# A two-layer streaming trunk on one core: the middle stage opened like a feed-forward, tiles moved around h, column sums inside the last product

## The chip, the cores and the metric

The kernel runs on one core of a Trainium2 chip. The engines are named as the profile names them: PE (TensorE, matmuls; PEld its weight loads), DVE (VectorE), ACT (ScalarE), POOL (GpSimd) and SP (SyncE, which only issues transfers here). The metric is the time of one execution on the device, in microseconds (us).

## The reference

Two sequences go through the same two layers: a prompt of 512 positions and a sample of 32, in all 544 columns. `mod` stands for nine vectors that each layer computes from a condition per sequence.

```python
def layer(x, c, ...):
    mod = (silu(c) @ w_ada + b_ada).reshape(B, N_MOD, 1, D)
    h = rmsnorm(x, norm_g[0]) * (1 + mod[:, 1]) + mod[:, 0]
    x = x + 0.5 * mod[:, 2] * swiglu(h, w_up1, w_down1)
    h = rmsnorm(x, norm_g[1]) * (1 + mod[:, 4]) + mod[:, 3]
    z = h @ w_in                       # pool | q | k | v | g | two gates
    pool_y = pool_mix(z_pool)          # trailing means over 2, 4, 8, 16 positions, a map per group
    y = retention(rope(z_q), rope(z_k), z_v, ret_state)
    ret_y = silu(z_g) * group_norm(y) * ret_gn
    merged = sigmoid(gate0) * (pool_y @ w_pool_out) + sigmoid(gate1) * (ret_y @ w_ret_out)
    x = x + mod[:, 5] * (merged @ w_o)
    h = rmsnorm(x, norm_g[2]) * (1 + mod[:, 7]) + mod[:, 6]
    x = x + 0.5 * mod[:, 8] * swiglu(h, w_up2, w_down2)
```

The width D is 1024, the feed-forward's inner width 2816, everything is float32. After two layers a last normalization gives y; states and the last 15 pool rows are outputs too.

## The kernel before

**Layout.** Activations lie transposed: the feature is the partition, 1024 features are KD = 8 tiles of 128 partitions, and the 544 columns are the free axis. All work is cut into two halves of HT = 272 columns. A float32 product is made of three matmuls on rounded operands: each operand is split into a high and a low part (h_hi and h_lo, u_hi and u_lo, m_hi and m_lo, w_hi and w_lo), and the products high by high, low by high and high by low are added up in PSUM. So each contraction step of 128 is three matmuls of 128x128 by 272 columns (`product`, L501; `unit_half` with follow, L526).

**Stages.** Each layer runs feed-forward, middle stage, feed-forward. Between them stands a turn (`turn`), which makes the next normalized input h from x. A stage's products come in units: a unit is one weight buffer of 2048 columns, split into high and low part. ACT rounds the high part (`split`, L924), DVE subtracts for the low part (L1253). There are two weight buffers, and SP fills a raw buffer when the split before last is done. Results land in four PSUM banks `acc`, as two pairs; pair p is handed over by the counters acc_ready[p] (PE to the others) and acc_free[p] (back).

**A feed-forward's end.** The second half of its inner width ends in eight products of 33 matmuls per column half (L501 with u). For each, DVE adds the result to x (`update_x`, L1420), ACT squares the new x (`square`, L936), POOL adds the squares up (L424). In the last product PE finishes column half 0, hands it over, and runs the column sums: a matmul with a matrix of ones over the added squares, for both halves, and one over the last square of half 0 (`column_sum`, L622), for which DVE must first update x for half 0 (`half_x`, L1380) and ACT square that. Then PE runs the 33 matmuls of half 1.

**The turn.** ACT takes the root of the sum (`norm_root`, L943), DVE the reciprocal (L1335), and then h is made tile by tile: DVE scales x (L1342), ACT rounds h_hi (`round_h`, L953), and the low part is subtracted by DVE for even tiles (L1364) and by POOL for odd ones (L414), for which ACT first adds the shift (L959). Eight tiles of column half 0 come first, then eight of half 1. PE follows the tiles as they come.

**The openings.** A feed-forward opens with four unit halves in this order: unit 0 of column half 0, unit 1 of half 0, unit 0 of half 1, unit 1 of half 1. The first and the third follow h tile by tile; unit 1's weights are split inside the turn (ACT's `split(1)` behind tile 5, DVE's `split_second`, L1389 and L1391, in two pieces). Between the h tiles ACT and DVE also evict the first result (Silu on ACT, L1015; the product and its two parts on DVE, L1443). The middle stage opens with the pool unit alone, both halves following h; the first q/k unit comes after that, its weights split amid the second half of h.

**The middle stage's order** is the table MID, written by hand: each engine walks through it and does its own share of each step. The steps of the opening are the pool unit ("pool", 0): three small fills of pf by DVE, then copies of the result into pf by ACT (L1108 to L1113); "w": a split; ("qk", 0): for each half ACT copies the result with its two partition halves swapped (L1090, L1091) into tmp, DVE rotates it into q and k (L1560 to L1566) and frees the pair; ("tail", 0): four transposes of the last pool rows on PE and copies by ACT; then "w" and the next units.

**SBUF.** Tiles are laid out in the order in which they are declared: x, h_hi, h_lo, raw, w_hi, w_lo, constants, small tiles, tmp, rstd, acted, prod, and behind them a region that the stages use in turn (u_hi, u_lo and others in a feed-forward; q, k, v, pf, m_hi, m_lo and others in the middle). A row of 544 float32 is 2,176 bytes of a partition.

Of the kernel before, what the change touches and what calls it, by code (L numbers as in the profile page):

```python
# [65 lines left out]
MID = (("pool", 0), ("w", 0), ("qk", 0), ("tail", 0), ("w", 1), ("win", 0), ("qk", 1), ("sc", 0), ("w", 0), ("win", 1),  # L66
# [14 lines left out]
for step_ in MID:  # L81
    if step_[0] in ("qk", "v", "pool", "map", "g"):
        SLOTS[step_] = len(SLOTS) % 2
# [30 lines left out]
def trunk_kernel(nc, x_prompt, x_sample, c_prompt, c_sample, cache_pool, state_ret, w_ada, b_ada,  # L114
# [4 lines left out]
    with ctx:  # L119
# [8 lines left out]
        h_hi, h_lo = sb("h_hi", [KD, T], F32R), sb("h_lo", [KD, T], F32R)  # L128
# [17 lines left out]
        prod = sb("prod", [2, 2, HT])  # L146

# [151 lines left out]
        def _(sp):  # L299
# [47 lines left out]
            def layer_loads(layer):  # L347
# [12 lines left out]
                for kind, n in MID:  # L360
                    slot = SLOTS.get((kind, n))
                    if kind == "qk":
# [113 lines left out]
        def _(pe):  # L476
# [17 lines left out]
            def product(out, ws, xs, nk, ready=None):  # L494


                for kk in range(nk):
                    if ready is not None and kk in (0, nk - 1):
                        pe.wait_ge(u_ready, ready + (2 * kk if kk else 2 * nk - 4))
# [111 lines left out]
            def column_sum(part, *hfs):  # L611

                src = (sq_sum, square_of(KD - 1))[part]
                if part == 0:
# [36 lines left out]

            def ffn(todo):
                for half in range(2):
                    place = half * (2 * HK + KD) - 4
                    for n in range(HK):
                        if half == 0 and n == 0:
                            begin_unit()
                            unit_half(0, 0, 0, follow=True)
                            pe.wait_ge(second_begun, seconds.at(1))
                            seconds.step()  # L660
                            unit_half(1, 0, 1, second=True)
                            unit_half(0, 1, 0, follow=True)
# [6 lines left out]
                    for n in range(KD):  # L669
# [78 lines left out]
            def middle():  # L748
                for kind, n in MID:
                    slot = SLOTS.get((kind, n))  # L750
                    if (kind, n) == MID[0]:
                        begin_unit()
                        seconds.step()
                        unit_half(slot, 0, 0, follow=True)
                        unit_half(slot, 1, 1, follow=True)
                    elif kind in ("qk", "g", "pool"):
                        block_unit(slot, between=INNER.get((kind, n)))
                    if kind == "pool":
                        pf_full = pair1.at(1)
                    elif kind == "tail":  # L760
                        tails.step()
                        pe.wait_ge(acc_free[1], pf_full)
# [130 lines left out]
        def _(act):  # L893
# [73 lines left out]
            def turn(s, first=False):  # L967
# [44 lines left out]
            def ffn(s, last_stage):  # L1012
# [3 lines left out]
                for half in range(2):  # L1016
# [18 lines left out]
                    for n in range(KD - half):  # L1035
                        down_steps(n, n % 2, half == 1)
# [45 lines left out]

# [650 lines left out]
```

## Time and profile before

| | us |
|---|---|
| median of 3 runs | 2470.28 (2469.05 to 2470.87) |
| the profiled execution | 2468.64 |
| its span | 2466.5 |
| PE busy in the span | 2400.9 |
| DVE busy | 1428.8 |
| ACT busy | 661.4 |
| POOL busy | 230.3 |

The span runs from the first to the last instruction of the one execution that the profile records. Matmuls overlap: one lasts 0.29 us, and the next starts before it ends, so PE's busy time says that something was on it, not how fast it went. Idle time in a row is given in brackets behind it, with the instruction that ended it.

### The profile page before, as it was taken

Reading aid. Unit: us, or ns where it says so; the run is one execution under the profiler, and the core shown is the slowest. Engines: PE = TensorE matmul, PEld = TensorE weight load, DVE = VectorE, ACT = ScalarE, POOL = GpSimd, SP = SyncE. Lnnn points to the kernel's source line nnn. Section 1 sums busy time; section 2 is a strip of 40 time slices with the busy share of each in tenths; the row PEclk is TensorE's granted clock in tenths of the full one; section 3 lists DMA queues with packets and bytes.
Section 4 is the critical chain, followed back from the end, with each engine's and each line's share of the span. In section 5 each row is a group of like instructions: output and inputs, shape, how many; then the busy total and the mean of one; then the engine's idle time right before and its main releaser. Section 6 shows DMA issues by size and latency. Waiting matters only on the chain.

```text
span 2466.5 us, 41665 instructions
## 1 busy us (share of the span) xinstructions
PE 2400.9 (97%) x18493; PEld 2330.7 (94%) x18493; DVE 1428.8 (58%) x2330; ACT 661.4 (27%) x918; POOL 230.3 (9%) x242
## 2 busy tenths in 40 slices
PE   7999999899999899999999999999999998999998
PEld 2999999899999899999989999998889998999997
DVE  2786885553744678673368778736454446333333
ACT  2321122433422422122242112124332224211222
POOL 1210110200100211000021101011010011000001
PEclk9999999999999999999999999999999999999999
DMA  8455563221223355552245455432122333223322
GB/s 271 133 167 159 166 178 99 85 71 42 82 86 86 94 166 158 156 145 75 76 124 171 149 165 178 133 108 69 41 68 78 95 95 86 81 71 111 90 64 68
DMA packets 401153, 279.95 MB, mean 114 GB/s; under 512 B 10090, under 2 KB 379218, under 8 KB 400846
## 3 DMA queue, kind: packets, MB, share of 16 engines
q1 hardware_dynamic: 379027, 204.73, 28.9%
q0 software_dynamic: 18432, 67.12, 8.4%
q10 hardware_dynamic: 3515, 5.45, 0.6%
q8 instruction: 145, 2.38, 0.4%
q14 instruction: 34, 0.28, 0.0%
HBM read 273.86 MB, written 3.40 MB: 112 GB/s over the span
## 4 chain that ended last, share of the span: by engine, by line
PE 91%; DVE 4%; ACT 3%; DMA 1%; issue 1%; SPq 0%; POOL 0%; DVEq 0%; ACTq 0%
PE acc L501 81%; PE acc L854 4%; DVE tmp L1342 1%; ACT h_hi L953 1%; DVE rstd L1335 1%; PE acc L526 1%; PE ps_sum L718 1%; ACT w_hi L924 1%; PE ps_sum L744 1%; DMA ada_raw<-in_w_ada 1%; ACT tmp L959 0%; PE ps_mod L582 0%; PE ps_mod L599 0%; PE ps_mod L725 0%; DVE h_lo L1364 0%
## 5 line engine op out<-in xcount | busy, mean ns | idle before, releaser
L501 PE MATMUL acc<-h_hi,w_hi 128*128 128x272 f32 x3632 | 1049.8, 289 | 0.3 <-ACT prod L1130 0.3
L501 PE MATMUL acc<-h_lo,w_hi 128*128 128x272 f32 x3632 | 1046.5, 288 | 0.0
L501 PE MATMUL acc<-h_hi,w_lo 128*128 128x272 f32 x3632 | 1045.2, 288 | 0.0
L501 PEld LDWEIGHTS acc<-h_hi,w_hi 128*128 128x128 f32 x3632 | 684.4, 188 | 1.9 <-issue 0.9
L501 PEld LDWEIGHTS acc<-h_lo,w_hi 128*128 128x128 f32 x3632 | 684.0, 188 | 0.4
L501 PEld LDWEIGHTS acc<-h_hi,w_lo 128*128 128x128 f32 x3632 | 682.8, 188 | 0.0
L1253 DVE TENSOR_TENSOR w_lo<-raw,w_hi 128x2048 fp32r<-128x2048 f32 (+3 forms) x218 | 413.9, 1899 | 269.1 <-ACT w_hi L924 267.8
L924 ACT ACTIVATE w_hi<-raw 128x2048 fp32r<-128x2048 f32 (+2 forms) x224 | 360.5, 1609 | 325.0 <-PE acc L501 216.4
L501 PE MATMUL acc<-u_lo,w_hi 128*128 128x272 f32 x1408 | 405.6, 288 | 0.0
L501 PE MATMUL acc<-u_hi,w_lo 128*128 128x272 f32 x1408 | 404.7, 287 | 0.0
L501 PE MATMUL acc<-u_hi,w_hi 128*128 128x272 f32 x1408 | 404.2, 287 | 0.0
L1275 DVE SCALAR_TENSOR_TENSOR ada_acc<-ada_raw,c_by,ada_acc 128x512 f32<-128x512 f32 x448 | 307.6, 746 | 0.3
L1015 ACT ACTIVATE acted<-acc 128x272 f32<-128x272 f32 x176 | 69.9, 397 | 790.9 <-PE acc L501 782.4
L501 PEld LDWEIGHTS acc<-u_hi,w_hi 128*128 128x128 f32 x1408 | 265.5, 189 | 0.2
L501 PEld LDWEIGHTS acc<-u_hi,w_lo 128*128 128x128 f32 x1408 | 265.0, 188 | 0.0
L501 PEld LDWEIGHTS acc<-u_lo,w_hi 128*128 128x128 f32 x1408 | 264.6, 188 | 0.2
L1443 DVE TENSOR_TENSOR prod<-acted,acc 128x272 f32<-128x272 f32 x176 | 76.8, 436 | 312.9 <-ACT acted L1015 306.2
L1420 DVE SCALAR_TENSOR_TENSOR x<-acc,coef,x 128x272 f32<-128x272 f32 (+2 forms) x270 | 93.1, 400 | 213.9 <-PE acc L501 183.3
L461 POOL DMA_DIRECT2D ada_raw<-in_w_ada x128 | 92.6, 724 | 726.2 <-DVE ada_acc L1275 713.5
L936 ACT ACTIVATE prod<-x 128x544 f32<-128x544 f32 (+1 forms) x62 | 37.7, 613 | 220.6 <-issue 113.3
L424 POOL TENSOR_TENSOR tmp<-prod 128x544 f32<-128x544 f32 x7 | 10.2, 1462 | 923.3 <-ACT prod L936 923.3
L526 PE MATMUL acc<-h_hi,w_hi 128*128 128x272 f32 x192 | 64.2, 334 | 24.5 <-DVE h_lo L1364 15.6
(201 smaller groups left out, 2423.8 us busy)
## 6 DMA issues: line engine op xcount, KB each, us to landing
raw<-in_w_up SPq DMA_DIRECT2D x176, 512.0 KB, 5.1
ada_raw<-in_w_ada POOLq DMA_DIRECT2D x128, 512.0 KB, 3.9
raw<-in_w_in SPq DMA_DIRECT2D x72, 512.0 KB, 4.6
raw<-in_w_down SPq DMA_DIRECT2D x64, 384.0 KB, 4.2
raw<-in_w_down SPq DMA_DIRECT2D x64, 320.0 KB, 3.4
raw<-in_w_o SPq DMA_DIRECT2D x32, 256.0 KB, 2.9
ada_raw<-in_w_ada SPq DMA_DIRECT2D x10, 512.0 KB, 6.4
raw<-in_w_pool_out SPq DMA_DIRECT2D x16, 256.0 KB, 2.8
```

The source lines that it names most:

```text
L461: pool.dma_start(ada_raw[slot][:, :, :], ada_source(l, c, kp)).then_inc(ada_landed[slot], 16)
L501: last = mm(out, ws(a, kk), xs(b, kk), start=(kk == 0 and n == 0), stop=(kk == nk - 1 and n == 2))
L526: last = mm(acc[:, 2 * bank + b, 0:HT], w[c][:, b, kk, :], (h_hi, h_lo)[d][:, kk, cols(hf)], start=(kk == 0 and n == 0), stop=(kk == KD - ...
L718: pe.matmul(ps_sum[:, 0, b * P:TP], v[:, b, own], masked[:, MASKED[b]:MASKED[b + 1]], start=(b == 0), stop=(b == JB - 1))
L854: last = mm(acc[:, 2 * b + hf, 0:HT], w[c][:, kk, b * P:(b + 1) * P], (m_hi, m_lo)[d][:, kk, cols(hf)], start=(kk == 0 and n == 0), stop=( ...
L924: act.activation(w_hi[p][:, 0:n], raw[p][:, 0:n], ACT.Copy).then_inc(w_rounded, 1)
L936: act.activation(square_of(n)[:, a:b], x[:, n, a:b], ACT.Square).then_inc(x_squared, 1)
L1015: act.activation(acted[:, p, 0, :], acc[:, 2 * p, 0:HT], ACT.Silu).then_inc(acted_ok, 1)
L1253: dve.tensor_tensor(w_lo[p][:, 0:n], raw[p][:, 0:n], f(w_hi[p][:, 0:n]), ALU.subtract).then_inc(w_split, 1)
L1275: last = dve.scalar_tensor_tensor(to[:, g, :], ada_raw[slot][:, e, :], by, to[:, g, :], ALU.mult, ALU.add)
L1420: last = dve.scalar_tensor_tensor(x[:, n, c:c + b - a], acc[:, 2 * p + hf, a:b], coef[:, s, 2, n, g:g + 1], x[:, n, c:c + b - a], ALU.mult ...
L1443: dve.tensor_tensor(prod[:, p, 0, :], acted[:, p, 0, :], acc[:, 2 * p + 1, 0:HT], ALU.mult).then_inc(acc_free[p], 1)
```

## The change

**Tiles moved.** Three unused tiles are declared around h: 40 float32 (160 bytes) ahead of h_hi, 32 (128 bytes) ahead of h_lo, 56 (224 bytes) behind it. Everything behind h moves by 512 bytes. A new tile `warm` of 256 bytes behind prod moves what lies behind it by 256 more.

**The middle stage's opening.** MID begins with a step "open" in place of ("pool", 0), ("w", 0) and ("qk", 0). PE does the feed-forward's four unit halves with the pool unit as unit 0 and the first q/k unit as unit 1. The q/k weights are therefore split inside the turn, as in a feed-forward. The swapped copy goes to `acted`, since `tmp` still holds scaled tiles of h.

**The column sums.** In the last product of a feed-forward's second half they stand inside column half 1: the sum over the added squares of half 0 ahead of contraction step 2, that over the last square of half 0 ahead of step 3, and that over the added squares of half 1 ahead of step 6. For the second-last row ACT does the split for the next stage before the square.

**The Silu table.** At the end of each turn into a feed-forward ACT runs a Silu on one column, so that its table is loaded there.

```diff
-MID = (("pool", 0), ("w", 0), ("qk", 0), ("tail", 0), ("w", 1), ("win", 0), ("qk", 1), ("sc", 0), ("w", 0), ("win", 1),
+MID = (("open", 0), ("tail", 0), ("w", 1), ("win", 0), ("qk", 1), ("sc", 0), ("w", 0), ("win", 1),
...
-        h_hi, h_lo = sb("h_hi", [KD, T], F32R), sb("h_lo", [KD, T], F32R)
+        sb("before_h_hi", [40])
+        h_hi = sb("h_hi", [KD, T], F32R)
+        sb("before_h_lo", [32])
+        h_lo = sb("h_lo", [KD, T], F32R)
+        sb("behind_h", [56])
...
+        warm = sb("warm", [64])
...
+            def open_stage():
+
+                begin_unit()
+                unit_half(0, 0, 0, follow=True)
+                pe.wait_ge(second_begun, seconds.at(1))
+                seconds.step()
+                unit_half(1, 0, 1, second=True)
+                unit_half(0, 1, 0, follow=True)
...
                             last = product(acc[:, 2 * (n % 2) + hf, 0:HT], lambda a, kk: w[a][:, kk, :],
                                            parts(u_hi, u_lo, hf), HK,
-                                           u_first + hf if n == 0 else None)
+                                           u_first + hf if n == 0 else None,
+                                           {2: lambda: column_sum(0, 0), 3: lambda: column_sum(1, 0),
+                                            6: lambda: column_sum(0, 1, again=True)}
+                                           if half and n == KD - 1 and hf else {})
                             if half and n == KD - 1 and hf == 0:
                                 done(1, last)
-                                column_sum(0, 0, 1)
-                                column_sum(1, 0)
...
-                    if (kind, n) == MID[0]:
-                        begin_unit()
-                        seconds.step()
-                        unit_half(slot, 0, 0, follow=True)
-                        unit_half(slot, 1, 1, follow=True)
+                    if kind == "open":
+                        open_stage()
+                        pf_full = 0, pair0.at(1)
+                        unit_half(1, 1, 1)
...
-                    if q == 5 and s != 1 and not first:
+                    if q == 5 and not first:
                         split(1)
                 if not first:
                     norm_root(1)
+                if s != 1:
+                    act.activation(warm[:, 0:1], eps, ACT.Silu)
...
+                        if half and n == KD - 2 and not last_stage:
+                            wait_group(0)
+                            split(0, SLOT)
+                            square(n, (acc_free[0], pair0.at(1)))
+                            continue
                         down_steps(n, n % 2, half == 1)
...
+                    if kind == "open":
+                        for later in range(KD, 2 * KD):
+                            round_h(1, later)
+                            if later == KD + 2:
+                                act.wait_ge(halo_ready, pf_t.at(1))
+                                pool_half(0, 0)
+                        swap(0, 1)
+                        pool_half(1, 0)
+                        split(0)
+                        swap(1, 1)
...
-                if s != 1 and before is not None:
+                if before is not None:
                     split_second()
...
+                    if kind == "open":
+                        halo(0)
+                        make_h(1, 1)
+                        pair0.step(2)
+                        if layer == 0:
+                            dve.wait_ge(const_in, 16)
+                        rope(0, 0, 1)
+                        split(0)
+                        rope(0, 1, 1)
```

`swap`, `pool_half`, `rope` and `halo` are the statements that stood in the "qk" and "pool" steps, now with the bank pair as an argument.

Three places in the order of the instructions. First PE at the end of layer 0's first feed-forward: u_hi and u_lo are the moving operands of the last product, ps_sum takes the column sums of tmp (the added squares) and prod (the last square). Before:

```order
L501 MATMUL acc<-u_hi,w_lo 128x272
L622 MATMUL ps_sum<-tmp,const 128x272 x2
L622 MATMUL ps_sum<-prod,const 128x272
L501 MATMUL acc<-u_hi,w_hi 128x272
L501 MATMUL acc<-u_lo,w_hi 128x272
```

After:

```order
L634 MATMUL ps_sum<-tmp,const 128x272
L511 MATMUL acc<-u_hi,w_hi 128x272
L511 MATMUL acc<-u_lo,w_hi 128x272
L511 MATMUL acc<-u_hi,w_lo 128x272
L634 MATMUL ps_sum<-prod,const 128x272
```

The sum over prod stood behind the first half's last matmul; now it stands behind the ninth matmul of the second half.

Second ACT at the same place, from the last two rows to the end of the turn's first half: prod takes squares, w_hi weight splits, rstd the root. Before:

```order
L936 ACTIVATE prod<-x 128x544
L924 ACTIVATE w_hi<-raw 128x2048
L936 ACTIVATE prod<-x 128x272
L943 ACTIVATE rstd<-ps_sum,const 128x272
L953 ACTIVATE h_hi<-tmp,coef 128x272 x2
```

After:

```order
L940 ACTIVATE w_hi<-raw 128x2048
L952 ACTIVATE prod<-x 128x544
L952 ACTIVATE prod<-x 128x272
L959 ACTIVATE rstd<-ps_sum,const 128x272
L969 ACTIVATE h_hi<-tmp,coef 128x272 x2
```

The weight split has moved ahead of the square of the second-last row.

Third DVE between the two halves of h in the turn into the middle stage, and at the stage's opening: w_lo of 1024 columns are the two pieces of the q/k split, pf the fills, acted or tmp the swapped copy. Before:

```order
L1364 SCALAR_TENSOR_TENSOR h_lo<-tmp,coef,h_hi 128x272
L1335 RECIPROCAL rstd<-rstd 128x272
L1342 SCALAR_TENSOR_TENSOR tmp<-x,coef,rstd 128x240
```

```order
L1364 SCALAR_TENSOR_TENSOR h_lo<-tmp,coef,h_hi 128x32
L1579 MEMSET pf 128x2x15
L1582 COPY pf<-cache_t 128x15 x2
L1253 TENSOR_TENSOR w_lo<-raw,w_hi 128x2048
L1560 SCALAR_TENSOR_TENSOR q<-acc,const 128x272
```

After:

```order
L1400 SCALAR_TENSOR_TENSOR h_lo<-tmp,coef,h_hi 128x272
L1425 TENSOR_TENSOR w_lo<-raw,w_hi 128x1024
L1427 TENSOR_TENSOR w_lo<-raw,w_hi 128x1024
L1371 RECIPROCAL rstd<-rstd 128x272
L1606 MEMSET pf 128x2x15
L1609 COPY pf<-cache_t 128x15 x2
L1378 SCALAR_TENSOR_TENSOR tmp<-x,coef,rstd 128x240
```

```order
L1400 SCALAR_TENSOR_TENSOR h_lo<-tmp,coef,h_hi 128x32
L1594 SCALAR_TENSOR_TENSOR q<-acc,const 128x272
L1596 SCALAR_TENSOR_TENSOR acted<-acted,const 128x272
L1594 SCALAR_TENSOR_TENSOR k<-acc,const 128x272
L1596 SCALAR_TENSOR_TENSOR acted<-acted,const 128x272
L1600 TENSOR_TENSOR q<-q,acted 128x272
L1600 TENSOR_TENSOR k<-k,acted 128x272
L1289 TENSOR_TENSOR w_lo<-raw,w_hi 128x2048
```

The q/k split and the fills now stand ahead of h's second half, and the first rotation ahead of the split for the unit after it.

## Rows read from the trace of the kernel before

**Rows 1.** The page: its head, its part 4 by engine, one group of part 5.

```profile
span 2466.5 us, 41665 instructions
...
PE 91%; DVE 4%; ACT 3%; DMA 1%; issue 1%; SPq 0%; POOL 0%; DVEq 0%; ACTq 0%
...
L501 PE MATMUL acc<-h_hi,w_hi 128*128 128x272 f32 x3632 | 1049.8, 289 | 0.3 <-ACT prod L1130 0.3
```

**Rows 2.** Waits of PE, whole span: waiter, releaser, us in total, times, longest.

```profile
PE acc L526 <- DVE h_lo L1364: 15.6, 10, 2.8
PE ps_sum L622 <- ACT prod L936: 7.7, 5, 2.3
```

**Rows 3.** Windows, PE: length, busy (count), granted clock; of u, h, m, L1's q/k.

```profile
2185.00:2245.00 60.00, 60.00 (x484) 1.00 0.33 96
2251.00:2379.00 128.00, 128.00 (x1023) 1.00 0.30 84
719.00:742.00 23.00, 23.00 (x185) 1.00 0.32 93
...
1685.40:1688.80 3.40, 3.40 (x17) 0.52 0.27 92
```

**Rows 4.** Timeline of PE at two feed-forward ends: start, length, instruction, idle time before.

```profile
458.01 1.08 PE L622 MATMUL ps_sum<-tmp,const 128*128 128x272 f32 x4
461.35 0.72 PE L622 MATMUL ps_sum<-prod,const 128*128 128x272 f32 x2 [2.25 <-ACT prod L936]
...
2444.20 0.73 PE L622 MATMUL ps_sum<-prod,const 128*128 128x272 f32 x2 [0.28 <-ACT prod L936]
```

**Rows 5.** Timeline of ACT at the end of layer 0's first feed-forward.

```profile
455.20 0.66 ACT L936 ACTIVATE prod<-x 128x544 f32<-128x544 f32 x1 [6.29 <-issue]
455.76 1.91 ACT L924 ACTIVATE w_hi<-raw 128x2048 fp32r<-128x2048 f32 x1
```

**Rows 6.** Timeline of DVE at the same place.

```profile
457.70 2.29 DVE L1253 TENSOR_TENSOR w_lo<-raw,w_hi 128x2048 fp32r<-128x2048 f32 x1 [2.58 <-ACT w_hi L924]
459.91 0.49 DVE L1380 SCALAR_TENSOR_TENSOR x<-acc,coef,x 128x272 f32<-128x272 f32 x1
462.63 1.85 DVE L1335 RECIPROCAL rstd<-rstd 128x272 f32<-128x272 f32 x1 [2.22 <-ACT rstd L943]
```

**Rows 7.** The chain that ended last, in order of time: start, us, what.

```profile
488.43 12.29 PE acc L501 x96
501.16 12.06 PE acc L501 x96
...
1250.89 1.86 DVE rstd L1335
...
1278.20 122.52 PE acc L501 x978
...
1659.95 1.87 DVE rstd L1335
...
1699.77 12.06 PE acc L501 x96
```

**Rows 8.** Timeline of ACT in the turn to layer 1, second half of h.

```profile
1266.14 1.31 ACT L953 ACTIVATE h_hi<-tmp,coef 128x240 fp32r<-128x240 f32 x4 [4.63 <-DVE tmp L1342]
...
1268.67 1.28 ACT L1015 ACT_TABLE_LOAD   x1
...
1275.59 0.69 ACT L959 ACTIVATE tmp<-tmp,coef 128x240 f32<-128x240 f32 x2
```

**Rows 9.** Timeline of DVE at the same place.

```profile
1270.39 0.44 DVE L1443 TENSOR_TENSOR prod<-acted,acc 128x272 f32<-128x272 f32 x1 [0.49 <-ACT acted L1015]
...
1271.56 1.69 DVE L1342 SCALAR_TENSOR_TENSOR tmp<-x,coef,rstd 128x240 f32<-128x240 f32 x4
```

**Rows 10.** Timeline of ACT and DVE, layer 0: swap and rotation of q/k half 0.

```profile
494.75 0.62 ACT L1090 ACTIVATE tmp<-acc 64x544 f32<-64x544 f32 x1 [3.83 <-PE acc L501]
...
497.91 0.43 DVE L1566 TENSOR_TENSOR k<-k,tmp 128x272 f32<-128x272 f32 x1
```

More of the change, by code:

```diff
@@ L80 @@
 SLOTS = {}
-for step_ in MID:
+for step_ in (("pool", 0), ("qk", 0)) + MID:
     if step_[0] in ("qk", "v", "pool", "map", "g"):
@@ L492, in done, with product @@
                 pairs[p].step()
-            def product(out, ws, xs, nk, ready=None):
+            def product(out, ws, xs, nk, ready=None, inside={}):
                 for kk in range(nk):
+                    if kk in inside:
+                        inside[kk]()
                     if ready is not None and kk in (0, nk - 1):
@@ L1190, in _ @@
                 turn(1)
-                for n in range(KD, 2 * KD):
-                    round_h(1, n)
-                    if n == KD + 3:
-                        split(1)
                 middle()
@@ L1550, in middle, with rope, halo @@
             def middle(layer):
[L1551 removed]
+                def rope(n, hf, p):
+                    swap_t.step()
+                    dve.wait_ge(swapped, swap_t.at())
+                    z = acted[:, hf, :, :]
+                    for a, (dst, scale) in enumerate(((q, 1.0), (k, DK ** -0.5))):
+                        step(dve.scalar_tensor_tensor(dst[:, n, cols(hf)], acc[:, 2 * p + a, 0:HT], scale,
+                                                      cos[:, cols(hf)], ALU.mult, ALU.mult))
+                        step(dve.scalar_tensor_tensor(z[:, a], z[:, a], scale, sin[:, cols(hf)],
+                                                      ALU.mult, ALU.mult))
+                    settled()
+                    for a, dst in enumerate((q, k)):
+                        last = dve.tensor_tensor(dst[:, n, cols(hf)], dst[:, n, cols(hf)], z[:, a], ALU.add)
+                    last.then_inc(acc_free[p], 1)
+                    pairs[p].step()
+                def halo(n):
+                    step(dve.memset(pf[:, :, 0:HALO], 0.0))
+                    cache = cache_t[:, :].rearrange("p (l t g) -> p l g t", l=DEPTH, g=GROUPS)
+                    for b in range(2):
+                        last = dve.tensor_copy(pf[:, b, HALO + TP:S0], cache[:, layer, 2 * n + b, :])
+                    last.then_inc(halo_ready, 1)
+                for kind, n in MID:
+                    if kind == "open":
+                        halo(0)
[6 more added lines that the diff above has]
+                        rope(0, 1, 1)
                     if kind in ("w", "w_map", "lo", "lo_side"):
@@ L1575, in middle @@
                     elif kind == "pool":
-                        if n:
-                            tails.step()
-                            dve.wait_ge(tails_t, tails.at())
-                        step(dve.memset(pf[:, :, 0:HALO], 0.0))
-                        cache = cache_t[:, :].rearrange("p (l t g) -> p l g t", l=DEPTH, g=GROUPS)
-                        for b in range(2):
-                            last = dve.tensor_copy(pf[:, b, HALO + TP:S0], cache[:, layer, 2 * n + b, :])
-                        last.then_inc(halo_ready, 1)
+                        tails.step()
+                        dve.wait_ge(tails_t, tails.at())
+                        halo(n)
                         for p in range(2):
```

65 lines of the change are left out of this document (26 added, 39 removed).

## The prediction

> **What bounds the kernel now.** I read the page first. The span is 2466.5 us, and the chain of work that ended last lies on TensorE (PE) for 91% of it and on VectorE (DVE), ScalarE (ACT) and transfers for the rest [rows 1]. So there are two ways to a shorter time: a shorter step from one matmul to the next, which counts more than ten thousand times, and less waiting of PE at the few places where a stage ends and the next one's input is made. The list of PE's own waits says where these are: the matmuls that follow the making of h (L526) waited 15.6 us in ten pieces for DVE, and the column sums (L622) 7.7 us in five pieces for a square on ACT [rows 2]. The change goes after both ways.
>
> The step I read from windows that hold matmuls of one kind and no idle time. A matmul lasts 0.29 us and overlaps the next ones, and a window counts those that overlap its edges, so the step is (window + 0.29) / count: for h as moving operand 128.29/1023 = 125.4 ns, for u 60.29/484 = 124.6 ns, for m 23.29/185 = 125.9 ns, all 272 columns wide, at a granted clock of 1.00 [rows 3].
>
> **Part 1: the stretches around h.** They change no instruction, only where tiles start. The program's layout puts h_hi at byte 33,920 of each partition before and 34,080 after, h_lo at 51,328 and 51,616; u and m move by 768 = 3 x 256 bytes, the weight tiles by 512 = 2 x 256. A row of h, u or m is 2,176 bytes, 8.5 x 256, a half of it 1,088, 4.25 x 256. Counted modulo 256, the two parts hi and lo of one slice started at the same place before (h_lo lies 68 x 256 behind h_hi), at 0, 64, 128 or 192; u's parts lie 93.5 x 256 apart, so 128 modulo 256, and start at 32, 96, 160 or 224; m's start there too, but its parts lie a whole multiple of 256 apart. After, h's parts lie 68.5 x 256 apart and start at 32, 96, 160, 224: as u's do, in both respects. The three families of rows 3 fit a dependence on the distance of the parts: same place 125.4 and 125.9, half of 256 apart 124.6. That u runs in another stage (other weights, less work on DVE beside it) speaks for caution, but the window of h that I took is from the same feed-forward stage as u's, with DVE equally light. So I take u's step for h: 0.84 ns less. The matmuls of L501 with h as moving operand are three groups of 3,632 each, of which the first waited 0.3 us in all [rows 1]; they run without a wait, so 10,896 x 0.84 ns = **9.2 us**. Bounds: nothing, and 12 us.
>
> Which rule stands against it? No row shows PE waiting for another engine's access. The Trainium skill, "SBUF — State Buffer", section "Who interferes with whom", says that only the port pair shared by DVE and GpSimd causes contention and that PE never waits on anyone; it knows no dependence of a matmul on where its operand starts. By that rule the stretches are worth nothing and 125.4 and 124.6 would differ for other reasons; that is rival B below.
>
> **Part 2: the column sums inside the last product.** I work it out at the end of layer 0's first feed-forward. Before, PE ends the product's first half at 458.01, runs two sums (1.08 us), waits 2.25 us and runs the third at 461.35 [rows 4]. It waits for this chain: ACT squares x at 455.20 and only then splits a weight (455.76), DVE does its part of the split from 457.70 to 459.9, then updates x (459.91), ACT squares that [rows 5, 6], and the third sum starts. All that follows (root, reciprocal at 462.63 on DVE, scaling, h) hangs on the third sum. After, ACT splits first: it no longer waits for DVE's update of x (about 1 us, twice the 0.49 of a half [rows 6]) nor runs the square (0.56 us, from 455.20 to 455.76) ahead, so the split, DVE's part, the update and the square come about 1.6 us earlier: the square is done at about 459.7. PE meanwhile does two steps of the second half, the first sum, one more step: 458.01 + 6 x 0.125 + 0.54 + 3 x 0.125 = 459.7. (A sum costs half of 1.08.) So the third sum comes at 459.7 instead of 461.35, **1.65 us** earlier, and the 33 matmuls of the second half now lie in the time in which h is made, where PE has to wait anyway. The moved split delays the square of the second-last row and POOL's addition by 1.3 us; the first sum needs that addition at 458.8, and the addition now ends near 458.1: 0.7 us of slack. The other two places (end of layer 1's first feed-forward, start of layer 1) waited a little less, so I take **1.4 us** each. At the kernel's end no split stands in the chain; the wait there was 0.28 us [rows 4], so I take **0.3**. Together 4.75; bounds 3 and 5.5.
>
> **Part 3: the Silu table loaded early.** In a turn into a feed-forward ACT loads the table (1.28 us) between two roundings of h, when the first Silu comes [rows 8], and DVE waits 0.49 us for that Silu in the middle of making h [rows 9]; PE follows DVE's h there. After, the load comes right behind the last root, where ACT waited 4.63 us for DVE before it rounded h's second half [rows 8]. So 0.49 us in each of three turns, **1.45 us**; in the first turn PE does not wait for h, so nothing. Bounds 0 and 3 x 1.28.
>
> **Part 4: the middle stage's opening.** Before, PE does the pool unit (both halves, 96 matmuls) as h is made and only then the first q/k unit. In layer 0 the reciprocal of the first half starts at 462.63 (call it R), the pool unit ends at 488.43 = R + 25.8, q/k takes 12.05, the tail 0.68, and the next unit starts at 501.16 = R + 38.53 [rows 6, 7]. After, the opening is that of a feed-forward: pool half 0, q/k half 0, pool half 1, then q/k half 1. A feed-forward turn shows its length: from R = 1250.89 to 1278.20 is 27.31 us with 144 matmuls done [rows 7]. Against that turn the middle has no eviction on DVE between the h steps (from the wait before 1270.39 to 1271.56: 1.66 us [rows 9]), and three small fills of pf, by my estimate 0.3 us (the shortest DVE row here, 0.43 us for 272 columns [rows 10], bounds one of 15 columns), are added ahead of h's second half. The split of the second weight moves ahead of the second reciprocal and delays it by 2.9 us, but that is inside the 27.31, as the feed-forward has it there as well. So PE has pool and half of q/k done at R + 25.95: the second half of h comes no earlier than before, yet 48 matmuls more lie behind it.
>
> Then a **new wait**: q/k half 1 goes to bank pair 1, which is free when ACT has swapped q/k half 0 and DVE has rotated it. From the start of the swap (494.75) to the end of the last addition (497.91 + 0.43) that takes 3.59 us [rows 10]; ACT can start it when its last rounding is done, in the feed-forward turn at 1275.59 + 0.69 = 1276.28, 1.9 us before 1278.20 [rows 7, 8]. So PE waits 3.59 - 1.9 = 1.7 us (nothing hides it; queued behind it on PE are only the q/k half and the tail). The split for the next unit stands on DVE behind that rotation and on ACT behind the copy of pool half 1, and is done some 4 us before PE needs it. Sum: 25.95 + 1.7 + 48 x 0.125 + 0.68 = R + 34.3, against 38.53: **4.2 us**. In layer 1 R is 1659.95 and the next unit starts at 1699.77, R + 39.8 [rows 7]: the granted clock was 0.52, the lower of its two levels (1.2 GHz of 2.4), from 1685.4 to 1688.8 [rows 3], inside the q/k unit, after the long wait for h. Whether it falls again I can't tell; half of these 1.3 us gives **4.85**. Together 9.05; bounds 4 (h or the rotation 2.5 us later in each) and 13 (no wait at bank pair 1, no fall of the clock).
>
> **The sum.** 9.2 + 4.75 + 1.45 + 9.05 = 24.4 us. The profiled execution took 2468.64 us (span 2466.5 and 2.1 around it), so 2444.2; the median of the runs is 2470.28, which I take as the base: **2445.9 us**, 1.0% less.
>
> **Rivals.** B, the stretches do nothing: the step of h stays at 125.4 ns. For it: u and h differ in more than the address, m starts like u and is the slowest. Then 2445.9 + 9.2 = 2455.1. C, the new opening gains nothing: h's second half, delayed by the moved split, and the wait for the swap and rotation eat the 48 matmuls; the wait would have to be 5.9 us instead of 1.7, for instance if the clock falls in both openings while PE runs. Then 2445.9 + 9.05 = 2455.0. B and C together: 2464.2. D, slower: the new starts of h are worse than any of the three families, because of something that no row shows. It decides from the point where the step of h reaches 125.4 + 15.2/10,896 us = 126.8 ns; at 127.4 ns the gains of parts 2 to 4 (15.2 us) are outweighed by 21.8 us and the time is 2476.9. The slowest family of rows 3 stands at 125.9, so nothing speaks for it but that it is untried. That the change does not do what it says is ruled out for the layout and for the order of the instructions, which are as described; whether the order pays is C.
>
> **How the numbers follow.** Forecast 0.70, B 0.15, C 0.08, both 0.04, D 0.03. The forecast's own range, from the bounds of the parts (9.2 may be 12, 9.05 may be 13; or each some 3 less), is 2438 to 2452; with B and C taken in, 2438 to 2457, and what is left out is the pair B and C, D, and the tails of the forecast. A difference of 0.2% (4.9 us) is about what a measurement of this kernel can tell from no change. Faster by more: 0.70 + 0.15 + 0.08 and half of 0.04 = 0.95; within: 0.02; slower: 0.03.
>
> **What would show it.** Windows of h matmuls: 124.6 ns per step (right) or 125.4 (B). At the stage ends: the third column sum 1.7 us behind the end of the product's first half, no wait ahead of the second half's matmuls. In the turns into a feed-forward: the table load before the second half of h, and no wait of DVE for the first Silu. In the openings: 144 matmuls done 26 us after the first reciprocal, then a wait of PE for DVE's k of about 1.7 us, and the next unit at R + 34. The prediction is wrong if the step of h is not u's, or if that new wait is longer than 4 us.

## The result, and the profile after

| | before | after |
|---|---|---|
| median of the runs, us | 2469.66 (2466.66 to 2470.87, 4 runs) | 2445.51 (2442.91 to 2448.38, 4 runs) |
| the profiled execution | 2468.64 | 2448.38 |
| its span | 2466.5 | 2446.5 |

The ratio is 0.9904, with a 95% interval from 0.9887 to 0.9921: 24 us less, where 24.4 were forecast (2445.9). The profiled execution is the longest of its four, so the two traces account for 20 us. Its shares of the path are nearly as they were [rows 1]: TensorE (PE) holds 91% of it in both.

**The step of the h matmuls.** Windows of PE that answer to [rows 3] (length, busy and count, granted clock), in order: u, h, m, and the stretch of low clock in layer 0's opening.

```profile
2168.00:2226.00 58.00, 58.00 (x468) 1.00 0.35 100
2234.00:2362.00 128.00, 128.00 (x1032) 1.00 0.30 84
711.00:733.00 22.00, 22.00 (x177) 1.00 0.34 98
487.40:490.70 3.30, 3.30 (x16) 0.50 0.00 0
```

Read as before, (window + 0.29) / count: u 124.6 ns, h 124.3, m 125.9. Only h has changed, from 125.4. The chain of waits shows it without any window: the stretch of 978 matmuls behind layer 1's first opening took 122.52 us [rows 7] and takes 121.59.

**The waits.** PE's own list, to hold against [rows 2] (waiter, releaser, us in total, times, longest).

```profile
PE acc L536 <- DVE h_lo L1400: 9.5, 6, 2.7
PE ps_sum L634 <- POOL tmp L432: 7.8, 5, 2.9
PE acc L511 <- DVE k L1600: 4.6, 4, 1.9
...
PE ps_sum L634 <- ACT prod L952: 1.3, 1, 1.3
```

Before, the sums' wait for POOL was this:

```profile
PE ps_sum L622 <- POOL tmp L424: 5.8, 2, 2.9
```

The wait for h fell from 15.6 to 9.5 us. The wait of the column sums for the square fell from 7.7 to 1.3. Their wait for POOL's addition grew from 5.8 us in two pieces to 7.8 in five: three new ones of 0.7 us, which no step of the prediction had. The wait for k at bank pair 1 is there, four times, 1.9 us at the longest.

**A feed-forward's end** (layer 0's first), timelines of PE, ACT, DVE and POOL, which answer to [rows 4 to 6].

```profile
457.40 0.72 PE L634 MATMUL ps_sum<-tmp,const 128*128 128x272 f32 x2 [0.66 <-POOL tmp L432]
...
458.34 0.62 PE L634 MATMUL ps_sum<-prod,const 128*128 128x272 f32 x2
...
453.84 2.29 DVE L1289 TENSOR_TENSOR w_lo<-raw,w_hi 128x2048 fp32r<-128x2048 f32 x1 [0.92 <-ACT w_hi L940]
...
459.52 1.85 DVE L1371 RECIPROCAL rstd<-rstd 128x272 f32<-128x272 f32 x1 [2.97 <-ACT rstd L959]
...
456.72 0.43 ACT L952 ACTIVATE prod<-x 128x272 f32<-128x272 f32 x1 [2.36 <-DVE x L1416]
...
454.43 2.91 POOL L432 TENSOR_TENSOR tmp<-tmp,prod 128x544 f32<-128x544 f32 x1 [7.54 <-ACT prod L952]
```

The first half of the product ends at 455.82: the last matmul ahead of the first sum starts at 456.45, the next could follow 0.125 later, and six of half 1 lie before it. The square, on which the old order waited, is done at 457.15. But POOL's addition, which took 1.37 us before, takes 2.91 and ends at 457.34; the first sum waits for it, and the third comes behind one more step, at 458.34. From the end of the first half to the reciprocal (R) it is 3.70 us, where it was 4.62 (462.63 less 458.01).

**The openings**, from the chain of waits in order of time (start, us, what): layer 0, whose R of 459.52 stands above, then layer 1.

```profile
487.10 7.80 PE acc L511 x48
495.33 11.95 PE acc L511 x96
...
1646.57 1.86 DVE rstd L1371
...
1674.11 7.79 PE acc L511 x48
1682.33 11.94 PE acc L511 x96
```

The next unit starts at R + 35.8 in both layers, against 38.53 and 39.8 before [rows 7]. The 48 matmuls of q/k half 1 take 7.8 us, not the 6.3 that they take at full clock in the kernel with the start alone (below): the granted clock stands at 0.50 in their first 3.3 us, which is the lower of its two levels.

### The profile page after: what moved, and what is told of

Same layout as the page of the kernel before. It is cut to its first block, busy times and chain, and to the rows that moved or that the text cites. A ratio compares the mean times of both kernels' runs of the same rounds, so it can differ in the third digit from the quotient of the medians.

```text
span 2446.5 us, 41671 instructions
## 1 busy us (share of the span) xinstructions
PE 2391.8 (98%) x18493; PEld 2319.7 (95%) x18493; DVE 1428.3 (58%) x2330; ACT 662.0 (27%) x922; POOL 234.9 (10%) x242
## 4 chain that ended last, share of the span: by engine, by line
PE 91%; DVE 4%; ACT 2%; DMA 1%; issue 1%; POOL 1%; SPq 0%; DVEq 0%; ACTq 0%
PE acc L511 81%; PE acc L870 4%; DVE tmp L1378 1%; PE acc L536 1%; DVE rstd L1371 1%; PE ps_sum L735 1%; ACT w_hi L940 1%; ACT h_hi L969 1%; PE ps_sum L761 1%; DMA ada_raw<-in_w_ada 1%; POOL tmp L432 0%; PE ps_sum L634 0%; DVE h_lo L1400 0%; PE ps_misc L609 0%; ACT tmp L975 0%
## 5 line engine op out<-in xcount | busy, mean ns | idle before, releaser
L511 PE MATMUL acc<-h_hi,w_hi 128*128 128x272 f32 x3632 | 1048.1, 289 | 4.1 <-DVE k L1600 3.7
L1280 DVE TENSOR_TENSOR u_lo<-prod,u_hi 128x272 fp32r<-128x272 f32 x176 | 78.4, 446 | 6.1
```

What stands on the lines that cost most here:

```text
L511: last = mm(out, ws(a, kk), xs(b, kk), start=(kk == 0 and n == 0), stop=(kk == nk - 1 and n == 2))
L1280: dve.tensor_tensor(lo, src, f(hi), ALU.subtract).then_inc(done, 1)
```

## Experiments on the stretches

All times of runs below are medians, and each ratio is against runs of the kernel before on the same chip.

**Without the stretches, and the stretches alone.** In the first, h lies where it lay before; in the second, the three unused tiles are all that is added to the kernel before.

```diff
-        sb("before_h_hi", [40])
         h_hi = sb("h_hi", [KD, T], F32R)
-        sb("before_h_lo", [32])
         h_lo = sb("h_lo", [KD, T], F32R)
-        sb("behind_h", [56])
+        sb("behind_h", [128])
```

> The changed kernel without the three stretches: h_hi and h_lo start where they did before the change, everything behind h stays where the change put it. Theory A (the start addresses of h set the step from one matmul to the next): the step of the h matmuls in a window without waits goes back from 124.3 to 125.4 ns, and 10,896 of them cost 12 us, so about 2457.5 us against the changed kernel's 2445.5, a ratio to the kernel before of 0.995. Theory B (the shorter step comes from the new order or from the other things that moved): step 124.3 ns, 2445.5 us, ratio 0.990.

> The kernel before with the three stretches and nothing else. Theory A (start addresses set the step): the h step falls from 125.4 to 124.3 ns and the time by 12 us, to about 2457.5 us, ratio 0.995; the waits of TensorE at the stage ends stay as they were. Theory B (stretches are worth nothing): step 125.4 ns, 2469.7 us, ratio 1.000. If A and B both held in part, the gains of this run and the loss of the run without stretches would not be the same size.

Without: 2457.98 us, ratio 0.995 (0.9934 to 0.9965). Alone: 2458.85 us, 0.9955 (0.9938 to 0.9972), 10 us less than the kernel before beside it. The chain's stretch of 978, without the stretches:

```profile
1274.61 122.52 PE acc L509 x978
```

and with the stretches alone:

```profile
1275.43 121.60 PE acc L505 x978
```

That is 125.3 ns a matmul when they are taken out and 124.3 when they alone are put in; the rest of the kernel does not touch it. Rival B is out.

**Which of the two it is, start or distance.** Bytes ahead of h_hi, ahead of h_lo and behind: 160, 128, 224 in the changed kernel; 160, 0, 352 with the start alone; 0, 128, 384 with the distance alone; and 160, 64, 288 for a distance of 64.

```diff
-        sb("before_h_lo", [32])
-        sb("behind_h", [56])
+        sb("behind_h", [88])
```

> The changed kernel with stretches of 160, 0 and 352 bytes: h starts at 32 modulo 64 as in the changed kernel, but hi and lo of one slice lie a whole multiple of 256 bytes apart, as before the change and as m's parts do. Theory A1 (the distance of the two parts modulo 256 is what counts, as the prediction read it from h, u and m): the h step is that of m and of the old h, 125.4 to 125.9 ns, so 2457.5 to 2463 us, ratio 0.995 to 0.997. Theory A2 (where a slice starts modulo 64 is what counts): 124.3 ns, 2445.5 us, ratio 0.990.

> The changed kernel with stretches of 0, 128 and 384 bytes: h starts at multiples of 64 as before the change, but hi and lo of one slice lie 128 modulo 256 apart, as u's parts do. Theory A1 (the distance counts): h step 124.3 to 124.6 ns, 2445.5 to 2449 us, ratio 0.990 to 0.992. Theory A2 (the start modulo 64 counts): 125.4 ns, 2457.5 us, ratio 0.995. If both count, the step lies between, here and in the run with the start alone.

> The changed kernel with 64 instead of 128 bytes ahead of h_lo: starts at 32 modulo 64 as in the changed kernel, the two parts 64 modulo 256 apart. Theory A (any distance that is no multiple of 256 will do when the start is 32 modulo 64): h step 124.3 ns, 2445.5 us, ratio 0.990. Theory B (only 128 will do): 125.4 ns, 2457.5 us, ratio 0.995; something between says that the step is a mean over the starts, each with its own price.

The same stretch of the chain, with the start alone, the distance alone, and a distance of 64, one kernel each; for the distance alone also the 576 matmuls of h behind layer 0's first opening:

```profile
1271.18 122.66 PE acc L510 x978
```

```profile
78.95 71.68 PE acc L510 x576
...
1267.69 122.84 PE acc L510 x978
```

```profile
1271.97 122.83 PE acc L511 x978
```

In the stretch of 978 none has the short step; all are as slow as the layout of before (122.52) or a little slower. But the kernel with the distance alone is not slow everywhere. Its first 576 matmuls of h took 71.68 us, 124.4 ns each, where the kernel before took 72.21, the changed one 71.59, and those with the start alone and with a distance of 64 took 72.30 and 72.41. The medians are 2455.62 us (ratio 0.9943, 0.9928 to 0.9958), 2452.67 (0.9933, 0.9918 to 0.9948) and 2458.6 (0.9962, 0.9949 to 0.9975). So A2 falls: a start at 32 modulo 64 does not do it, and with the right start another distance does not. A1 holds in some stretches and fails in others, and what decides between them is not shown. Only start and distance together gave the short step throughout. That the first two took 2 to 5 us less than the kernel without stretches has several causes. With the distance alone some stretches are short. For both it is partly the clock: in the profile with the start alone neither opening had the stretch of low clock, and in the one with the distance alone only one had (each is 1.5 us, below). The rest is within the spread of the runs (2451.75 to 2456.45 for the distance alone).

**Which matmuls gain.** Behind the openings PE does a unit's 48 matmuls for column half 0, then its 48 for half 1. Starts of the first matmul of half 0, of half 1, and of the next unit's half 0, before and in the changed kernel, in the stretch of 978:

```profile
1284.04 0.29 PE L501 MATMUL acc<-h_hi,w_hi 128*128 128x272 f32 x1
...
1290.07 0.29 PE L501 MATMUL acc<-h_hi,w_hi 128*128 128x272 f32 x1
...
1296.07 0.29 PE L501 MATMUL acc<-h_hi,w_hi 128*128 128x272 f32 x1
```

```profile
1273.35 0.29 PE L511 MATMUL acc<-h_hi,w_hi 128*128 128x272 f32 x1
...
1279.28 0.29 PE L511 MATMUL acc<-h_hi,w_hi 128*128 128x272 f32 x1
...
1285.28 0.29 PE L511 MATMUL acc<-h_hi,w_hi 128*128 128x272 f32 x1
```

Half 0 went from 6.03 to 5.93 us, 125.6 to 123.5 ns a matmul; half 1 takes 6.00, 125.0 ns, in both. The whole gain lies in half 0 here. In the changed kernel its slots start at 32 or 160 modulo 256, those of half 1 at 96 or 224. All are 32 modulo 64, so "32 modulo 64" doesn't tell the fast half from the other.

**Another operand.** If it is the address and not something about h, u must become slower when it is laid as h was.

```diff
-        u_hi, u_lo = sb("u_hi", [HK, T], F32R, st), sb("u_lo", [HK, T], F32R, st)
+        sb("before_u_hi", [8], stack=st)
+        u_hi = sb("u_hi", [HK, T], F32R, st)
+        sb("before_u_lo", [32], stack=st)
+        u_lo = sb("u_lo", [HK, T], F32R, st)
+        sb("behind_u", [24], stack=st)
```

> The changed kernel with u laid as h lay before the change: u_hi starts at a multiple of 256 bytes, u_lo a whole multiple of 256 behind it. Theory A (the addresses set the step, whatever the tile): the step of the u matmuls rises from 124.5 to 125.4 ns; 4,224 of them cost 4 us, 2449.5 us, ratio 0.992. Theory B (the step hangs on the stage or the tile and the stretches of h are a special case): u stays at 124.5 ns, 2445.5 us, ratio 0.990.

```profile
2172.00:2222.00 50.00, 50.00 (x400) 1.00 0.35 101
```

The step of u is 50.29 / 400 = 125.7 ns, and the time is 2449.7 us, 3.0 more than the changed kernel beside it (2446.71), with ranges that overlap; 4,224 matmuls of 1.1 ns are 4.6. So u's step follows its layout as h's does.

## Experiments on the stage changes

**The split's order.** Only ACT's order for the second-last row is undone; the sums stay inside the product.

```diff
-                        if half and n == KD - 2 and not last_stage:
-                            wait_group(0)
-                            split(0, SLOT)
-                            square(n, (acc_free[0], pair0.at(1)))
-                            continue
```

> The changed kernel with one step undone: for the second-last row ACT squares before it splits the weight, as before the change; the sums stay inside the product. Theory A (POOL's addition is long because VectorE's split runs beside it): POOL's addition is back at 1.37 us and done in time, but VectorE's split now holds the update of x, the first reciprocal comes about 4.3 us behind the end of the first half as before the change, 0.6 us later at three places: 2447.5 us, ratio 0.991. Theory B (POOL's addition is long for another reason, such as the square ending later): it stays at 2.9 us. If the order of the split was worth the 1.65 us that the prediction gave it, three places cost 4.5 us: 2450 us.

2447.45 us, ratio 0.9915 (0.9902 to 0.9929). POOL and PE at the same place:

```profile
452.97 1.37 POOL L432 TENSOR_TENSOR tmp<-tmp,prod 128x544 f32<-128x544 f32 x1 [6.85 <-ACT prod L952]
...
455.80 0.62 PE L634 MATMUL ps_sum<-tmp,const 128*128 128x272 f32 x2
...
459.37 1.85 DVE L1366 RECIPROCAL rstd<-rstd 128x272 f32<-128x272 f32 x1 [1.94 <-ACT rstd L959]
```

POOL's addition is back at 1.37 us, since VectorE's split (454.73) now begins behind it; theory A stands. The first half ends at 455.05, so R comes 4.32 us behind it. At the three places R stands this far behind the first half's end (us): 4.62, 4.33, 4.25 before; 4.32, 4.32, 4.25 here; 3.70, 3.69, 3.70 in the changed kernel. So the sums inside the product alone gain 0.3, 0 and 0 us; the split's order gains about 0.6 each.

**The sums together, two steps later.** Ahead of step 4 both, so that POOL is done when PE comes there.

```diff
-                                           {2: lambda: column_sum(0, 0), 3: lambda: column_sum(1, 0),
+                                           {4: lambda: (column_sum(0, 0), column_sum(1, 0)),
                                             6: lambda: column_sum(0, 1, again=True)}
```

> The changed kernel with the column sum over the added squares and the one over the last square both ahead of contraction step 4 of the last product's second half (in the changed kernel: ahead of steps 2 and 3). In the changed kernel POOL's last addition took 2.91 us instead of 1.37, so TensorE waited 0.66 us for it ahead of the first sum and came to the third sum 2.5 us behind the end of the product's first half. Theory A (POOL's addition is what holds the root back, and the third sum stands idle behind the matmuls of one more step): the wait for POOL at these sums goes, the third sum starts about 1.9 us behind the first half's end, the first reciprocal 3.05 instead of 3.7 us behind it, three places, 2 us in all: 2443.5 us, ratio 0.9895. Theory B (the root is held by the square of the last row, as the prediction had it): nothing moves, 2445.5 us, ratio 0.990.

```profile
453.87 0.29 PE L511 MATMUL acc<-u_hi,w_hi 128*128 128x272 f32 x1
...
455.46 0.72 PE L634 MATMUL ps_sum<-tmp,const 128*128 128x272 f32 x2
...
457.20 1.85 DVE L1371 RECIPROCAL rstd<-rstd 128x272 f32<-128x272 f32 x1 [2.61 <-ACT rstd L959]
```

The wait for POOL is all but gone: its addition ends at 455.40, and the first sum starts 0.09 us later than its turn. The first half ends at 453.87, where half 1 starts, so R comes 3.33 us behind it, as it does at the other two places: 0.37 less than in the changed kernel, where 0.65 were expected. 2443.34 us, ratio 0.990 (0.9887 to 0.9914): lower than the changed kernel, but the ranges overlap, so the gain is read from the traces. POOL's addition is again 2.92 us long here and still ends last.

**Without the early Silu.**

```diff
-                if s != 1:
-                    act.activation(warm[:, 0:1], eps, ACT.Silu)
```

> The changed kernel without the early Silu: the table is loaded again when the first Silu comes, between two roundings of h. By the prediction's term (VectorE's wait of 0.49 us in each of three turns) it costs 1.45 us: 2447.0 us, ratio 0.991. By the turns of the changed kernel's trace, which were 0.98, 0.97 and 0.52 us shorter from the first reciprocal to the end of the 144 matmuls, 2.5 us: 2448 us, ratio 0.991; the turns then take 27.3 us again. If the load is hidden beside VectorE's work, nothing: 2445.5 us.

2448.22 us, ratio 0.9919 (0.9906 to 0.9933). Layer 1's first turn, DVE and the chain's end, without it; the load of 1.28 us then stands at 1258.84, ahead of the first Silu:

```profile
1260.56 0.44 DVE L1477 TENSOR_TENSOR prod<-acted,acc 128x272 f32<-128x272 f32 x1 [0.48 <-ACT acted L1031]
1261.03 0.30 DVE L1276 CAST u_hi<-prod 128x272 fp32r<-128x272 f32 x1
...
1241.11 1.86 DVE rstd L1369
...
1268.36 121.59 PE acc L511 x978
```

and in the changed kernel:

```profile
1251.80 1.28 ACT L1005 ACT_TABLE_LOAD   x1
...
1260.57 0.84 DVE L1278 CAST u_hi<-prod 128x272 fp32r<-128x272 f32 x1
...
1260.49 0.77 POOL L422 TENSOR_TENSOR h_lo<-tmp,h_hi 128x272 fp32r<-128x272 f32 x1 [0.89 <-ACT tmp L975]
...
1241.18 1.86 DVE rstd L1371
...
1267.51 121.59 PE acc L511 x978
```

From R to the end of the 144 matmuls: 27.25 without, 26.33 with it, 0.92 us. The two other turns differ by 0.95 and 0.49, together 2.4 us. VectorE's wait of 0.48 is only half of it. The load also stood ahead of ACT's later roundings of h, and PE follows those tiles too: the next rounding begins at 1260.42 without it and at 1259.11 with it. How much of the rest this is was not taken apart. A part is given back: the cast, 0.30 us long without, takes 0.84 us now that POOL's subtraction starts 0.08 us ahead of it.

**The old opening in the changed kernel.** The table MID, the unit halves on PE and what ACT and DVE do in them are as before; all else is changed.

```diff
-MID = (("open", 0), ("tail", 0), ("w", 1), ("win", 0), ("qk", 1), ("sc", 0), ("w", 0), ("win", 1),
+MID = (("pool", 0), ("w", 0), ("qk", 0), ("tail", 0), ("w", 1), ("win", 0), ("qk", 1), ("sc", 0), ("w", 0), ("win", 1),
...
```

> The changed kernel with the middle stage's opening of before: the pool unit alone follows h, the first q/k unit comes behind it; stretches, column sums and Silu stay changed. By the prediction's term 9.05 us are lost: 2454.5 us, ratio 0.994. By the changed kernel's trace, in which the next unit started 2.7 and 4.1 us earlier behind the first reciprocal, 6.8 us: 2452.3 us, ratio 0.993. If the opening was worth nothing (the wait for VectorE's rotation eats it), 2445.5 us, ratio 0.990. The next unit would start 38.5 us behind the first reciprocal in layer 0.

2452.48 us, ratio 0.9936 (0.9922 to 0.9949), so the opening is worth 7 us by the times. Chain and DVE of layer 0:

```profile
457.91 1.85 DVE L1352 RECIPROCAL rstd<-rstd 128x272 f32<-128x272 f32 x1 [2.97 <-ACT rstd L953]
...
483.79 13.49 PE acc L508 x96
497.72 11.93 PE acc L508 x96
```

The next unit starts at R + 39.8, not 38.5: the q/k unit takes 13.49 us where it took 12.29 [rows 7], because here the granted clock fell inside it (0.56 from 483.8 to 487.2). In layer 1 it is R + 39.7. At equal clock the new opening is therefore worth 4.0 and 3.9 us. The counterpart, the new opening with no fall, is in the profile of the kernel with the start alone:

```profile
461.31 1.86 DVE rstd L1370
...
488.85 6.32 PE acc L510 x48
495.61 12.04 PE acc L510 x96
```

R + 34.3, with PE's wait ahead of it as long as ever (1.87 us). In the eleven profiles with the new opening there are 22 such halves; 15 took 7.7 to 9.0 us and seven 6.3. In five of the profiles one layer shows the one and the other layer the other, behind the same wait.

**A further version,** beside the changed kernel on the same chip: the sums together, and 128 bytes between the parts of yp, m and ry as well.

```diff
...
+                sb("before_m_lo", [32], stack=st2)
...
+            sb("before_ry_lo", [32], stack=st)
...
```

> The changed kernel once more, beside the three others of this set. 2445.5 us, ratio 0.990. What its opening costs depends on the granted clock: with a fall to the lower level inside the first q/k unit's half 1 the next unit starts 35.8 us behind the first reciprocal and the 48 matmuls take 7.8 us, without it 34.3 and 6.3 us.

> The changed kernel with two more edits: both first column sums ahead of step 4, and stretches of 128 bytes between the high and the low part of yp, m and ry, so that their parts too lie 128 modulo 256 bytes apart and start at 32 modulo 64, as h's and u's now do. Theory A (the addresses of the moving operand set the step, whatever the tile): their step falls from 125.4 to 124.3 ns; about 1,560 matmuls in the steady streams save 1.7 us, the sums 0.4 us at three places, 2442.5 us, ratio 0.9890. Theory B (the addresses matter only for h): 2444.5 us, ratio 0.9898, steps of m, yp and ry as before.

The changed kernel took 2446.71 us (2442.41 to 2447.11; ratio 0.9913, 0.9898 to 0.9928), this one 2443.28 (2441.48 to 2444.60; 0.9902, 0.9888 to 0.9917). It is ahead by the medians, but the ranges overlap, so it isn't shown to beat it. A window of m in it, and the middle stage's stretch of 576 matmuls in layer 0, in the changed kernel and here:

```profile
708.00:731.00 23.00, 23.00 (x185) 1.00 0.33 94
```

```profile
735.56 71.85 PE acc L511 x576
```

```profile
732.60 71.61 PE acc L518 x576
```

The step of m is 125.9 ns, as before: m did not gain, though its parts now lie as u's do. Its matmuls also run in another order: the two column halves take turns in each contraction step, where h, u, yp and ry do one half of a product at a time. Whether that is why was not tried. In the stretch of 576 the matmuls of yp and ry, 96 each, stand among 384 of h, and it went from 71.85 to 71.61 us. If the 0.24 us are theirs, they are 1.25 ns on each of the 192, as much as h and u show. So theory A fails for m, and the size of the gain speaks for it in yp and ry.

## Why the prediction was right, step by step

The time was met within half a microsecond, but by four terms of which two were too small and two too large. The mechanisms held but for one step of part 2; that the misses cancel so closely is luck.

| term | forecast, us | shown, us | from |
|---|---|---|---|
| stretches | 9.2 | 10 to 12 | step 125.4 to 124.3 ns times 10,896; run with them alone |
| column sums | 4.75 | 2.4 | R behind the first half's end, three places: 2.1; the kernel's end: 0.3 |
| Silu table | 1.45 | 2.4 | three turns, with and without |
| openings | 9.05 | 6.8 | next unit behind R: 38.53 to 35.8, 39.8 to 35.8 |

They add up to 22 to 24 us. The span shows 20, because in this one execution the clock was low elsewhere: the sums at the end of both middle stages, whose code is unchanged, stood in a stretch of low clock (six took 3.10 us, instead of 1.66 and 2.00), R came 1.45 and 1.1 us later behind them, and the last transposes cost about 0.9. The three other runs were 2.6 to 5.5 us shorter than this one.

**Part 1** was right in kind, its size a little low. The prediction took u's step for h, 124.6; h went to 124.3. What it read from the three families, that the distance of the two parts decides, is not enough: the distance alone gave the short step in some stretches and not in others, and the start alone in none that is shown. It came out right because the new layout copies u's in both respects. Rivals B and D had no hold. What the prediction weighed against this part, the Trainium skill's "SBUF — State Buffer", "Who interferes with whom", speaks of engines that disturb each other. The run with the stretches alone changed no instruction of any engine, and the step fell by 1 ns all the same.

**Part 2** failed in one step: "0.7 us of slack" for POOL's addition. That the update and the square come earlier was right, and by more than was said (the square is done 1.3 us behind the first half's end, 1.7 were forecast). But the moved split put VectorE's part beside POOL's addition, which grew from 1.37 to 2.91 us and ended 1.5 us behind the end of the first half instead of 0.1. So the third sum came at 2.5 us, not 1.7, and 0.92 us were gained instead of 1.65 at the first place, 0.64 and 0.55 instead of 1.4 at the others. The slack was worked out with POOL's duration from a place where it ran alone. At 1.37 us it would have been in time, as it started only 0.7 us later behind the first half's end than before, not 1.3. (With the 1.3 the slack was added up too large: the addition ended at 457.31 before, so 1.3 later is 458.6, not 458.1.) The trace of before had a row in which the two overlap, at the end of layer 0's middle stage (DVE, then POOL):

```profile
835.02 2.29 DVE L1253 TENSOR_TENSOR w_lo<-raw,w_hi 128x2048 fp32r<-128x2048 f32 x1 [0.91 <-ACT w_hi L924]
```

```profile
835.61 2.90 POOL L424 TENSOR_TENSOR tmp<-tmp,prod 128x544 f32<-128x544 f32 x1 [2.34 <-ACT prod L936]
```

The same section of the Trainium skill says that a VectorE instruction with two SBUF inputs contends with a GpSimd instruction that reads SBUF; the split's part is one (raw and w_hi), and the trace agrees: 2.91 us beside it, 1.37 when the order is undone. The prediction read that section for PE and missed it for POOL.

**Part 3:** mechanism right, size low, 0.49 against 0.8 a turn. It priced the one wait that the list shows and left out the roundings behind the load on ACT's own queue; that these make up the difference is argued, not shown.

**Part 4:** its 4.2 us for layer 0 holds at equal clock (4.0, 3.9), its R + 34.3 was met to the tenth where the clock did not fall (34.3 and 34.2), its new wait was 1.88 us for 1.7, and PE had the 144 matmuls done at R + 25.7 for 25.95 (487.10 less 1.88 and R). What was over-sized is the clock: the prediction took no fall in layer 0 and half of one in layer 1; this profile has both, 1.5 us each. Of the eleven profiles with the new opening, ten pay for one or two.

## What to carry to other kernels

When a long row of matmuls has two steps in one trace for operands that lie differently, copy the faster one's layout whole, start and distance both: the rule that one reads out of three examples may be wrong while the copy still works, and a run with the layout alone settles it for little. When an instruction is moved, look at what runs beside its followers on the engines that share a port, and take the duration of the neighbour from a row in which the two overlap: here the trace of before had one. And when a wait is removed, price everything that was queued behind the cause on its own engine, not only the waiter in the list.

## What had not been expected of the hardware

- The step of the 272-column matmuls of h and u depends on where the high and low parts of the moving operand start: 124.3 to 124.6 ns when both start at 32 modulo 64 and lie 128 modulo 256 bytes apart, 125.3 to 125.7 in the old layout, with the start alone and with a distance of 64. With the distance alone it is 124.4 in one stretch and 125.6 in another. It isn't bound to one tile, since u laid like the old h is slow. In h the gain lies in one column half alone (125.6 to 123.5 ns). What makes it is open, and m, which has the fast layout in the last version and stays at 125.9, shows that the layout is not all of it.
- POOL's addition beside VectorE's split takes twice its time (1.37 to 2.91 us), and in one turn VectorE's cast beside POOL's subtraction took nearly three times its own (0.30 to 0.84).
- The granted clock falls to the lower of its two levels (0.50, so 1.2 of 2.4 GHz) in some executions and not in others, at the same place, behind the same wait of 1.9 us of PE: 48 matmuls took 7.7 to 9.0 us in 15 of 22 cases and about 6.3 in seven. What decides it stays open; no run kept PE busy through that wait.
